# A chunked recurrence's 64x64 inverse: its transpose turned on VectorE instead of multiplied on TensorE

### What is the reference?

```python
def step(S, inp):
    r_t, w_t, k_t, v_t, a_t, b_t = inp
    sa = jnp.einsum('bhvk,bhk->bhv', S, a_t)
    S = S * w_t[:, :, None, :] + sa[..., None] * b_t[:, :, None, :] + v_t[..., None] * k_t[:, :, None, :]
    return S, jnp.einsum('bhvk,bhk->bhv', S, r_t)

xs = (r, decay, k, v, -kk, kk * a)     # each with time as its first axis
_, out = lax.scan(step, jnp.zeros((B, H, N, N), jnp.float32), xs)
```

### Which lines change?

VectorE's `transpose` turns each 32x32 block of X into XT, so the second set of products in `extend` and ScalarE's copy of them are left out. `join` takes one 64x64 weight per chunk and head instead of two 32x32 weights. For this, the mask that keeps `BA` (`inner`) sets the block between the two halves to zero, and that block is copied aside to `FAR` for `join_halves`. XT0 is kept as 32-wide blocks, in two predicated copies with the `FAR` copies between them. `XT` is set to zero by GpSimd once, and the copies of `T21` and of the block between the halves are each split into two of 32 partitions.

```diff
@@ -630,6 +630,7 @@
     maska = buf("maska", [P, 2, C])
     near = buf("near", [P, LEVELS, B], I32)
     first = buf("first", [P, C], I32)
+    inner = buf("inner", [P, 2, C])
 
     BK = key_blocks
     QK = [buf(f"QKS{i}", [P, 2, GP, P]) for i in range(2)]
@@ -640,7 +641,8 @@
               for m in range(2))
     TM = [shared(HEADS, B) for _ in range(JOIN + 1)]
     X, T21 = shared(HEADS, B), shared(HEADS, B)
-    XT0 = shared(HEADS, C)
+    FAR = T21
+    XT0, XC = shared(HEADS, B), shared(HEADS, B)
     XT = [buf(f"XTL{i}", [P, HEADS, C]) for i in range(2)]
     VS, KS, BT = ([buf(f"{n}{i}", [P, PAIRS, 2, C]) for i in range(2)] for n in ("VS", "KS", "BT"))
     AKV, RR, U = (buf(n, [P, 2, PAIRS, C]) for n in ("AKV", "RR", "U"))
@@ -665,8 +667,8 @@
     bank = [banks[:, i, :] for i in range(8)]
     PAIR, STATE = banks[:, 0:2, :], banks[:, 2:4, :]
 
-    names = ("bk_in1 qk_in0 qk_in1 gv_in masks_in masks_set zeroed presets spare_zero "
-             "b_prod a_prod k_prod t_prod x_prod xt_prod x12_prod as_prod u_prod m_prod akv_prod rs_prod o_prod "
+    names = ("bk_in1 qk_in0 qk_in1 gv_in masks_in masks_set zeroed presets "
+             "b_prod a_prod k_prod t_prod x_prod x12_prod as_prod u_prod m_prod akv_prod rs_prod o_prod "
              "ko_prod akv0_prod gls_prod qs_prod go_prod turned "
              "ba_kept x0_kept ga_kept ak_kept tm_kept x_kept xt_kept t21_kept x12_kept rr_kept u_kept s_kept akv_kept "
              "turn_kept gs_kept go_kept k_scaled b_scaled gk_scaled s_decayed rk "
@@ -696,7 +698,8 @@
     with nc.Block() as block:
         @block.sync
         def _(sp):
-            sp.dma_start(maska[:], maska_d).then_inc(s["masks_in"], 16)
+            for mask in (maska, inner):
+                sp.dma_start(mask[:], maska_d).then_inc(s["masks_in"], 16)
             sp.dma_start(maskb, maskb_d[:, 0]).then_inc(s["masks_in"], 16)
             sp.dma_start(maskd, maskd_d).then_inc(s["masks_in"], 16)
 
@@ -797,7 +800,7 @@
 
             pool.memset(S[0][:], 0.0)
             pool.memset(GS[0][:], 0.0)
-            for b in GA:
+            for b in (*GA, *XT):
                 ins = pool.memset(b[:], 0.0)
             ins.then_inc(s["zeroed"], 1)
             pool.wait_ge(s["zeroed"], 1)
@@ -848,7 +851,7 @@
 
             def near_and_gla(d):
                 after(pe, "ba_kept", d + 1)
-                after(pe, "x0_kept", d + 1)
+                after(pe, "x0_kept", 2 * d + 2)
                 pe.wait_ge(s[f"qk_in{d % 2}"], 16 * (d // 2 + 1))
                 for q in range(PAIRS):
                     for e, b, rows in QTR:
@@ -870,46 +873,40 @@
                 else:
                     after(pe, "x_kept", JOIN * d + l - 1)
                 for a, q, h in heads():
-                    for e, b, rows in QTR:
-                        last = pe.matmul(bank[4][rows, h * B:(h + 1) * B], BA[d % 2][rows, a, q, 0, b * B:(b + 1) * B],
-                                         x[rows, h, :], start=True, stop=True)
+                    for e in range(2):
+                        last = pe.matmul(bank[4][half(e), h * B:(h + 1) * B], BA[d % 2][half(e), a, q, 0, :],
+                                         x[half(e), h, :], start=True, stop=True)
                 last.then_inc(s["t_prod"], 1)
 
             def extend(d, l):
-                xt = XT0 if l == 1 else XT[d % 2]
+                xt = XT0 if l == 1 else XC
                 after(pe, "tm_kept", JOIN * d + l)
-                if l == 1:
-                    after(pe, "x12_kept", d)
-                    after(pe, "spare_zero", 1)
-                else:
+                if l > 1:
                     after(pe, "xt_kept", JOIN * d + l - 1)
                 for a, q, h in heads():
                     for e, b, rows in QTR:
-                        last = pe.matmul(bank[4][rows, (HEADS + h) * B:(HEADS + h + 1) * B], xt[rows, h, b * B:(b + 1) * B],
+                        last = pe.matmul(bank[4][rows, (HEADS + h) * B:(HEADS + h + 1) * B], xt[rows, h, :],
                                          TM[l][rows, h, :], start=True, stop=True)
                 last.then_inc(s["x_prod"], 1)
-                for a, q, h in heads():
-                    for e, b, rows in QTR:
-                        last = pe.matmul(bank[6][rows, h * C + b * B:h * C + (b + 1) * B], TM[l][rows, h, :],
-                                         xt[rows, h, b * B:(b + 1) * B], start=True, stop=True)
-                last.then_inc(s["xt_prod"], 1)
 
             def join_halves(d):
                 after(pe, "x_kept", JOIN * (d + 1))
+                after(pe, "x0_kept", 2 * d + 2)
                 for a, q, h in heads():
                     for e in range(2):
                         upper, lower = QTR[2 * e][2], QTR[2 * e + 1][2]
-                        last = pe.matmul(bank[4][lower, h * B:(h + 1) * B], BA[d % 2][upper, a, q, 0, B:C],
+                        last = pe.matmul(bank[4][lower, h * B:(h + 1) * B], FAR[upper, h, :],
                                          X[upper, h, :], start=True, stop=True)
                 last.then_inc(s["t_prod"], 1)
 
             def extend_halves(d):
                 after(pe, "t21_kept", d + 1)
                 after(pe, "xt_kept", JOIN * (d + 1))
+                after(pe, "x12_kept", d)
                 for a, q, h in heads():
                     for e in range(2):
                         upper, lower = QTR[2 * e][2], QTR[2 * e + 1][2]
-                        last = pe.matmul(bank[6][upper, h * C + B:(h + 1) * C], T21[lower, h, :],
+                        last = pe.matmul(bank[6][upper, h * B:(h + 1) * B], T21[lower, h, :],
                                          XT[d % 2][lower, h, B:C], start=True, stop=True)
                 last.then_inc(s["x12_prod"], 1)
 
@@ -1156,18 +1153,26 @@
 
         @block.vector
         def _(dve):
-            def keep_cross(dst, d, prod, done):
+            def keep_cross(dst, d, mask, prod, done):
                 after(dve, prod, d + 1)
                 dve.tensor_tensor(dst[d % 2].rearrange("p a q k t -> p a q (k t)"),
                                   PAIR.rearrange("p a (q k) -> p a q k", q=PAIRS),
-                                  maska[:].rearrange("p k t -> p (k t)").unsqueeze(1).unsqueeze(1)
+                                  mask[:].rearrange("p k t -> p (k t)").unsqueeze(1).unsqueeze(1)
                                   .to_broadcast([P, 2, PAIRS, P]), ALU.mult).then_inc(s[done], 1)
 
             def keep_first_turned(d):
-                dve.copy_predicated(XT0[:].rearrange("p (a q) t -> p a q t", a=2),
-                                    first[:].unsqueeze(1).unsqueeze(1).to_broadcast([P, 2, PAIRS, C]),
-                                    PAIR.rearrange("p a (q k t) -> p a q k t", q=PAIRS, k=2)[:, :, :, 0, :]
-                                    ).then_inc(s["x0_kept"], 1)
+                def keep_block(b):
+                    return dve.copy_predicated(XT0[:].rearrange("p (a q) t -> p a q t", a=2),
+                                               first[:, b * B:(b + 1) * B].unsqueeze(1).unsqueeze(1).to_broadcast([P, 2, PAIRS, B]),
+                                               PAIR.rearrange("p a (q k t) -> p a q k t", q=PAIRS, k=2)[:, :, :, 0, b * B:(b + 1) * B])
+
+                keep_block(0).then_inc(s["x0_kept"], 1)
+                for e in range(2):
+                    upper = QTR[2 * e][2]
+                    dve.tensor_copy(FAR[upper].rearrange("p (a q) t -> p a q t", a=2),
+                                          PAIR[upper].rearrange("p a (q k t) -> p a q k t", q=PAIRS, k=2)[:, :, :, 0, B:C])
+                dve.wait_ge(s["x0_kept"], 2 * d + 1)
+                keep_block(1).then_inc(s["x0_kept"], 1)
 
             def keep_products(d):
                 after(dve, "a_prod", d + 1)
@@ -1181,6 +1186,16 @@
                 after(dve, "t_prod", (JOIN + 1) * d + l)
                 dve.copy_predicated(TM[l][:], near[:, l].unsqueeze(1).to_broadcast([P, HEADS, B]),
                                     bank[4][:, 0:HEADS * B].rearrange("p (h t) -> p h t", h=HEADS)).then_inc(s["tm_kept"], 1)
+
+            def keep_turned(d, l):
+                after(dve, "x_kept", JOIN * d + l)
+                if l < JOIN:
+                    ins = dve.transpose(flat(XC), flat(X))
+                else:
+                    after(dve, "u_prod", 2 * (d - 1))
+                    for e, b, rows in QTR:
+                        ins = dve.transpose(XT[d % 2][rows, :, b * B:(b + 1) * B], X[rows])
+                ins.then_inc(s["xt_kept"], 1)
 
             def right_side(d, e):
                 c = 2 * d + e
@@ -1269,8 +1284,9 @@
 
             dve.memset(leps, LN_EPS)
             dve.memset(geps, EPS)
-            dve.memset(bank[6][:], 0.0).then_inc(s["spare_zero"], 1)
-            dve.wait_ge(s["masks_in"], 48)
+            dve.wait_ge(s["masks_in"], 64)
+            for e in range(2):
+                dve.memset(inner[QTR[2 * e][2], 0, B:C], 0.0)
```

(27 more changed lines are left out.)

### What did one profiled run look like?

The page is one execution under the profiler, slowest core; times in us unless marked ns, Lnnn a source line. Parts: engine busy times, 40 slices in busy tenths (PEclk is TensorE's granted clock), DMA queues, the critical chain, the costliest instruction groups (busy, mean ns, idle before and its releaser), DMA issues. The chain is left out here.

```text
span 1261.4 us, 32583 instructions
## 1 busy us (share of the span) xinstructions
PE 1160.5 (92%) x14616; PEld 874.2 (69%) x14616; DVE 503.6 (40%) x872; ACT 377.6 (30%) x851; POOL 402.4 (32%) x282
## 2 busy tenths in 40 slices
PE   5999999999995877999988989799999999999997
PEld 4777777888884766666656654498888885555786
DVE  5588884500002232332332322234553006997243
ACT  6344332501112223133233232311101116776111
POOL 2232323233322012122122112222223435784662
PEclk9999998999997788989999998899999998999999
DMA  6011014432405110121121011410111112222411
GB/s 240 34 37 48 34 34 127 124 93 73 133 0 187 37 46 16 50 62 43 39 61 32 27 37 34 138 43 34 50 50 50 50 34 67 69 61 68 158 51 67
DMA packets 59903, 83.15 MB, mean 66 GB/s; under 512 B 3184, under 2 KB 45056, under 8 KB 59392
## 3 DMA queue, kind: packets, MB, share of 16 engines
q1 hardware_dynamic: 59776, 81.24, 19.6%
HBM read 64.38 MB, written 16.84 MB: 64 GB/s over the span
## 5 line engine op out<-in xcount | busy, mean ns | idle before, releaser
L1469 PE MATMUL ps<-HNH,WH 128*128 128x512 f32 x736 | 290.9, 395 | 0.0
L1469 PE MATMUL ps<-HNL,WH 128*128 128x512 f32 x736 | 287.1, 390 | 0.0
L1469 PE MATMUL ps<-HNH,WL 128*128 128x512 f32 x736 | 287.1, 390 | 0.0
L1469 PEld LDWEIGHTS ps<-HNH,WH 128*128 128x128 f32 x736 | 138.7, 188 | 32.0 <-issue 1.9
L1469 PEld LDWEIGHTS ps<-HNH,WL 128*128 128x128 f32 x736 | 138.8, 189 | 30.4 <-issue 1.9
L1469 PEld LDWEIGHTS ps<-HNL,WH 128*128 128x128 f32 x736 | 138.6, 188 | 29.1
L1893 DVE CUSTOM_DVE_ANT_0 AR<-ps,GV,nsink 128x256 f32<-128x256 f32 x128 | 56.4, 477 | 88.0 <-PE ps L1708 87.9
L1050 PE MATMUL ps<-VQ,BK 128*128 128x512 f32 x128 | 70.8, 658 | 4.1 <-POOL BK L796 2.1
L1852 ACT ACTIVATE AR<-AR,nm 128x256 f32<-128x256 f32 x128 | 63.6, 499 | 18.7 <-DVE nm L1893 18.6
L1050 PE MATMUL ps<-WO,BK 128*128 128x512 f32 x128 | 64.9, 619 | 0.0
L1457 POOL CAST WH<-WA 128x1024 fp32r<-128x1024 f32 x16 | 19.3, 1205 | 138.3 <-PE ps L1469 108.5
(11 more groups left out here) (288 smaller groups left out, 2065.9 us busy)
## 6 DMA issues: line engine op xcount, KB each, us to landing
GV<-in_w1t SPq DMA_DIRECT2D x18, 512.0 KB, 3.5
AR<-in_x SPq DMA_DIRECT2D x16, 512.0 KB, 5.2
WA<-in_w0t SPq DMA_DIRECT2D x16, 512.0 KB, 3.5
RAW<-in_w0t SPq DMA_DIRECT2D x8, 512.0 KB, 3.9
bk_dram<-BK SPq DMA_DIRECT2D x1, 4096.0 KB, 17.8
RAW<-bk_dram SPq DMA_DIRECT2D x8, 512.0 KB, 5.0
h_dram<-AR SPq DMA_DIRECT2D x8, 512.0 KB, 3.4
GV<-es_dram SPq DMA_DIRECT2D x32, 128.0 KB, 3.0
```

Of the source, the lines that this page charges most:

```text
L1469: last = pe.matmul(out, a, b, start=(k == 0 and i == 0), stop=(k == n - 1 and i == 2))
```

### What were the times without the change?

| what | value |
|---|---|
| time, median of three runs | 1257.01 us (1250.79 to 1260.33) |
| time of the profiled execution | 1263.24 us |
| its span in the profile | 1261.4 us |
| TensorE matmul busy | 1160.5 us (92%), 14,616 instructions |
| TensorE weight load busy | 874.2 us (69%) |
| VectorE busy | 503.6 us (40%) |
| ScalarE busy | 377.6 us (30%) |
| GpSimd busy | 402.4 us (32%) |
| from 385 to 735 us: TensorE, VectorE, ScalarE busy | 298.09, 104.14, 103.09 us of 350 |

### What happened to the run time?

The kernel with the change takes 1204.01 us (median of four runs, 1201.5 to 1208.5), the kernel before 1257.12 us beside it (four runs, 1250.79 to 1260.33).

A forecast was written before the change was run, and what follows sets the result against it. The prediction took TensorE, running its queue in order, as the recurrence's bound while VectorE keeps up. Its terms, -17 - 14 - 2 + 4 + 2 = -27 us, gave 1230 us, range 1214 to 1248 us.

The forecast's parts named there:

- The stalls: TensorE's issue stalls at the transposed products, 18.6 us: 14 us taken back, as other lines may stall in their place.
- The products: Transposed products removed from TensorE: 0.6 us a block, four levels in seven pairs, 17 us less.
- the first pair: First of the recurrence's eight pairs: bound by latency, so removing the transposed products there gives nothing.
- The joins: Joins on TensorE fall from 64 records to 32: 28 x 0.06, 2 us less.
- The copy of XT0 in four steps: VectorE's copy of XT0, 0.72 us, becomes four instructions of about 1.7 us together: about 0.5 us a pair, 4 us more.
- The turn ahead of the fourth join's copy: VectorE's transpose before the fourth join's copy: about 0.3 us each, 2 us more in all.
- VectorE's transposes: Transposes of 128x256, about 0.44 us each, mostly in idle time; if several times a copy, about 1270 us in all.

### Why was the prediction wrong?

The direction was right and the size was half. The main cause of the gain is that TensorE no longer runs out of instructions: in the recurrence it stood idle at the end of a 256-instruction block 29 times before, 35.6 us in all, and three times after, 1.8 us. With the transposed products put back on TensorE and read by nobody, the kernel took 1259.8 us beside 1264.2 us for the kernel before; with matmuls of constants in their place, 8 instructions where there were 128, it took 1220.9 us. Point by point, over the 50.8 us that the recurrence's main stretch lost (341.62 to 290.86 us):

- **The stalls, taken at 14 us: this is the step that failed.** The prediction read the 18.6 us of issue stalls at the products' own line and said that "the other lines may stall in their place". But a block is used up by all that TensorE does, and the stall falls on whatever line is at its end. The waits of the kernel before had the others in plain sight (5.9 us at the join's line, 5.2 us at the cross products', of which 1.3 us are another wait, 3.0 us at the solve's). With four data waits before and six after counted in, gaps over 0.3 us fell from 38.0 to 5.1 us, 32.9 us. The idea, that the stalls are late instructions and go with the instructions, was right.
- **The products, taken at 17 us, as 28 series of 64 records at 0.6 us.** They held TensorE for 25.8 us without the gaps. Of the 32 series, 14 took 0.67 to 0.72 us, 15, most of them broken by a stall, 0.8 to 1.0 us without the gap, and three at the lower clock level (1.2 GHz) 1.3 us each. That the first pair gives nothing was wrong as well: it had five of the stalls, 4.8 us, and fell from 34.3 to 25.7 us.
- **The joins, taken at 2 us less: they took 12.2 us more** (24.1 to 36.3 us). The price came from a row of 32 records with 32x32 weights. The new weights are 64x64, and for such weights the timeline of before held a price: 16 weight loads of the solved products took 0.54 us, so 32 take 1.08 us, which is near what a join then took (1.05 us against 0.69 us). Seen alone the joins still do no harm: 64x64 weights without the turning measured 0.9956 of the time before, since they also save 8 packets of instructions, and the turning without them measured 1204.3 us.
- **The copy of XT0 in four steps, taken at 0.5 us in each of eight pairs, 4 us more:** 0.9 us in each of the first three pairs, 2.7 us, and nothing later. In a later pair it ends at 528.25 us, 0.1 us before the next products start, and TensorE was busy until then. The size was near, the pairs were not those assumed.
- **The turn ahead of the fourth join's copy, taken at 2 us more:** about right in kind. TensorE waits for the kept joins 5.7 us in all, 1.5 us before: 4.2 us more. This is not the turn's alone: with the turning and the small joins the wait is 4.3 us, with the larger joins and no turning 2.8 us.
- **VectorE's transposes, feared to take several times a copy:** 0.39 to 0.45 us each for 128x256, as a copy of that size. At the fourth level they are four of 32x256 and take 1.8 us together, which the prediction did not price; no wait of TensorE was found to rest on them. VectorE stays far from full (18.3 of 41.55 us in a pair).

The sum as measured: -32.9 (gaps) - 25.8 (products) + 12.2 (joins) + 3.1 (the series after the joins) + 2.7 (the wait for the copy of XT0) - 10.1 (what is left in the other groups, between -4.3 and +1.5 each) = -50.8 us. The last term is not settled. TensorE spent 58.0 us of the stretch at the lower of its two clock levels (1.2 GHz) before and 35.9 us after, mostly in pairs with many stalls or waits, which would make the other groups shorter too; this was argued from the records and not tried. Of the 8.2 us by which the two spans differ outside this stretch, 7.0 us lie in the rest of the recurrence (68.6 to 61.6 us, with 2.5 us in two more stalls at a block's end before and none after) and 3.3 us in the projections of layer 0, which the change does not touch; 2.1 us were lost elsewhere.

The Trainium skill, "Runtime: NRT & Kernel Launch", section "Instruction fetch mechanics", says that instructions are refilled in blocks of 16 KiB, 256 of them; the 16,384-byte packets and the period of 256 agree. The same section calls the cost of crossing a block "mostly hidden", and says that the fetch is hidden since the sequencer hands out instructions more slowly than they arrive. Here that does not hold: with series of 32x32 matmuls, 35.6 us of a 341.6 us stretch were lost at block ends. The measurement decides.

### What carries over to other kernels?

Count instructions as a resource of their own. In this kernel a packet of 256 was fetched no faster than every 3.2 to 3.5 us (13 ns an instruction), while 62 weight loads and 62 matmuls of 32x32 went out in 0.54 us (4.4 ns each), so work made of tiny matmuls can be bound by the supply even where TensorE's busy share looks full. When "issue" idle time is spread over many lines in such a stage, add it up over all lines, and price a cut by the instructions it removes from the stage, not by the stalls at the line that goes.

### What was not expected of the hardware?

- The place of a stall says nothing about its cause: all 29 block-end stalls of the kernel before lie at one position in 256 records, on lines as different as the join, the solve and the cross products.
- TensorE goes on 1.2 to 1.6 us after the packet landed, and the packet itself takes about 1.0 to 1.2 us (medians of 1.02 to 1.15 us). In the starved stretch from 404 to 420 us packets start 3.7 to 3.9 us apart; the shortest distance in any of the six kernels is 3.24 us. In that stretch the fetch is one block ahead and no more: TensorE enters a block at 403.35, 407.19, 411.12 and 414.96 us, and only then, 1.1 us later each time (404.49, 408.31, 412.21, 416.06 us), starts the packet of the next, on whose instructions TensorE goes on 2.6 to 2.8 us after that start.
- 32 records with 64x64 weights on two parts of the array held TensorE for 1.05 us, 64 records with 32x32 weights on four parts for 0.69 us, with the same 32 columns: 33 and 11 ns a record. Fewer, larger weights cost half as much again for the same joins.
